# A hybrid decoder layer on eight cores: nineteen stream places, own-token norms in rows, three last products by column halves, fewer filler products

## The chip, the cores and the metric

One Trainium2 chip, 8 cores, one launch. All eight cores run the same program on rolled inputs; no core talks to another. The time is the device time of the slowest core in microseconds (us). TensorE multiplies (PE; its weight loads are PEld), VectorE is DVE, ScalarE is ACT, GpSimd is POOL, and SyncE (SP) issues nearly all DMAs.

## What is computed

One decoder layer on 512 tokens of width 1024: a first SwiGLU block, a token mixer, a second SwiGLU block, each behind an RMSNorm with shift and scale, and a last RMSNorm.

```python
mod = silu(c) @ w_ada + b_ada                 # 9 vectors of 1024
u = rms_norm(h, g_ffn1) * (1 + sc1) + sh1
h = h + 0.5 * gt1 * ((silu(u @ w1_gate) * (u @ w1_up)) @ w1_down)
u = rms_norm(h, g_mix) * (1 + sc2) + sh2
proj = u @ w_in                               # queries, keys, values, gates
y_a = nsa_attention(...)                      # compressed, selected and window branch
y_b = swa_sink_attention(...)
merged = sigmoid(gate_a) * (y_a @ w_up_a) + sigmoid(gate_b) * (y_b @ w_up_b)
h = h + gt2 * (merged @ w_out)
u = rms_norm(h, g_ffn2) * (1 + sc3) + sh3
h = h + 0.5 * gt3 * ((silu(u @ w2_gate) * (u @ w2_up)) @ w2_down)
return rms_norm(h, g_final)
```

## The kernel before

Every core computes the first block and the keys and values for all 512 tokens (its own 64 rolled to the end), since attention needs them; queries, mixer output and second block are computed for its own 64 tokens alone (`OWN`). Activations lie transposed in the first part: `hT` is 8 tiles of 128 features x 512 tokens. Order and waits are written out by hand: one instruction stream per engine, tied by semaphores.

**Opening.** The squares of `hT` are summed on DVE (`sum1`), PE sums over features (`ss1`, L1258), DVE makes the mean (L322), POOL the power -1/2 (L329), PE spreads it over partitions (L1264), DVE scales (`y`, L873). Between these steps `keep_busy` (L1251) issues filler products of the identity, 12 at first and 4, 4 and 3 more as the sums proceed (`WARM`, `WARM_STEPS`), 5 behind `ss1`, 6 behind the spread. DVE also multiplies the modulation weights row by row (`ada`, L854), 72 tiles that DMAs bring.

**First block.** 11 groups of gate/up products (L1285, L1299, L1200) and down products (L1219, L1237), three split products for each fp32 product; every weight is split by ACT (`split_hi`, L360) and DVE (`split_lo`, L364).

**Keys and values.** `keys` (L1327) for four key tiles, then the query projection Q (from the stream), then `keys` for the last tile `kb`, then `token_values` (L1355). The value weights are split early: ACT makes `v_w_hi` in one piece before the second norm and POOL `v_w_lo`.

**The stream.** From here all weights come as 57 blocks of 128 x 2048 fp32 (1 MB): Q 4, compression 4, merge gates 8, `UP` 4, `OUT` 4, gate/up of the second block `GU` 22, its down weights `DN` 11. `SLOTS = 16` places in SBUF take them in turn (`PLACE`); SP issues them in order (`load_place`, L526). The first 12 places wait for older tenants to leave, 4 more (10 to 13) for the key and value products; after that a block waits until PE has used the block before it in its place (`FREED_BY`). `project` (L1362) multiplies one or more blocks: the 64 tokens' column block is the stationary operand, the two halves of the output columns go to the two partition halves of one bank, so a result is 64 tokens x 2 halves as 128 rows.

**Mixer's end and own norms.** `UP` products, gates and their sum on DVE (L1145, L1148), transposes (L1514), `OUT` product into bank 6. Its rows are copied by ACT (L821), turned back to features x tokens by PE (L1526), added to `h_own` by DVE in eight steps (L1155), squared by ACT (L828), summed by PE in eight products (L1533), mean, power, spread over partitions by PE (L1536), scaled and shifted by DVE (L1172, L1174) into `u_own`. The second block runs in six chunks: `GU`, SiLU, product, transposes (L1548), `DN` into bank 6. After the last chunk the same steps (rows, turn, add, squares, sums, mean, power, spread) and the final gain give `out_T`, which one DMA stores.

Of the kernel before, what the change touches and what calls it, by code (L numbers as in the profile page):

```python
# [21 lines left out]
F32 = mybir.dt.float32  # L22
F32R = mybir.dt.float32r
I32 = mybir.dt.int32
ALU = mybir.AluOpType
# [32 lines left out]

V_G, V_SLOPE, V_SINK, V_FLAG = 72, 104, 108, 112
# [16 lines left out]
WARM = (12, 5, 6)  # L76
WARM_STEPS = {2: 4, 4: 4, 6: 3}
# [8 lines left out]
SLOTS = 16  # L86
EARLY = [14, 15]
# [23 lines left out]

PLACE, FREED_BY = EARLY + list(range(10)), [0] * (len(EARLY) + 10)
for _u in range(len(STREAM)):
    if _u == len(Q):
        PLACE += [10, 11, 12, 13]
        FREED_BY += [0] * 4
    PLACE.append(PLACE[_u])
    FREED_BY.append(_u + 1)
# [20 lines left out]
def allocate(nc, ctx):  # L139
# [44 lines left out]
    def parts(name, shape, raw_kb, hi_kb):  # L184
# [27 lines left out]
    k.vhi = at("v_w_hi", [P, DT, 3 * P], F32R, 130)  # L212
# [8 lines left out]
    k.norm2 = norm_buffers(k, 2, sq=142, total=122, xn=(124, 125, 126), u32=(127, 128, 129), ss=(2, 6), bc=(3, 7))  # L221
# [5 lines left out]
    k.blk = at("cmp_blocks", [P, 2, CMP_LEN // 2, KV, NCB], F32, 142)  # L227
# [7 lines left out]
           "kb": at("p_sliding", [P, PAIRS, 2 * P], F32, 130), "kc": at("p_cmp", [P, PAIRS, NCB], F32, 138)}  # L235
    k.pT = {"kw": at("pT_window", [P, KV, QT, 2 * P], F32, 32), "ks": at("pT_selected", [P, KV, QT, 2 * P], F32, 40),
            "kb": at("pT_sliding", [P, KV, 2, 2 * P], F32, 134), "kc": at("pT_cmp", [NCB, KV, 2 * P], F32, 138.5)}
    k.q = at("q_rows", [P, CH], F32, 124)
    k.y = at("y_T", [P, 2, REP, OWN], F32, 200)
    k.gm = at("merge_gates", [P, 2, HALF], F32, 142)  # L240
    k.mg = at("merge_parts", [P, 2, HALF], F32, 146)
# [3 lines left out]
    k.sq = at("own_squares", [P, DT, OWN], F32, 16)  # L245
    k.xn = at("own_xn", [P, DT, OWN], F32, 18)
    k.out = at("own_out", [P, DT, OWN], F32, 20)
    k.hg = at("own_h_gained", [P, DT, OWN], F32, 22)
# [5 lines left out]
              for j, kb in enumerate((74, 82, 90, 98, 58, 66, 106, 114, 150, 182, 158, 190, 166, 174, 206, 214))]  # L254
# [3 lines left out]
def norm_buffers(k, n, sq, total, xn, u32, ss, bc):  # L258

    s, at = Record(), k.at  # L260
    s.sq = at(f"sq{n}", [P, 4, T], F32, sq)
# [17 lines left out]
def norm_scalar_square(k, s, act, t, half=None):  # L279
    if t >= 4:  # L280
        act.wait_ge(s.s_sum, (half or 0) * (DT - 2) + max(1, t - 4))
    cols = tokens_of(half)
    k.nc.scalar.activation(s.sq[:, t % 4, cols], k.hT[:, t, cols], ACT.Square).then_inc(s.s_sq, 1)


def norm_sum(k, s, eng, builder, t, half=None):

    eng.wait_ge(s.s_sq, (half or 0) * DT + t + 1)
    if t > 1 or half:
        eng.wait_ge(s.s_sum, (half or 0) * (DT - 2) + t - 1)  # L290
    cols = tokens_of(half)
    builder.tensor_tensor(s.sum[:, cols], s.sq[:, 0, cols] if t == 1 else s.sum[:, cols], s.sq[:, t % 4, cols],
                          ALU.add).then_inc(s.s_sum, 1)


def norm_tensor_sums(k, s, pe, half=None):

    cols, h = tokens_of(half), half or 0
    for first, squares in ((True, s.sum[:, cols]), (False, s.sq[:, (DT - 1) % 4, cols])):
# [67 lines left out]
def build(nc, a):  # L367
    with ExitStack() as ctx:
# [34 lines left out]
        s_gx, s_th, s_ge, s_geT, s_geT_out = (S(x) for x in ("gelu_x", "gelu_tanh", "gelu", "gelu_turned",  # L403
                                                             "geluT_copied"))
        s_c2, s_c2_out = S("cmp_out"), S("cmp_copied")
# [10 lines left out]
        s_o_out, s_oT, s_h2 = S("out_copied"), S("out_turned"), S("h_after_mixer")  # L416
        s_sil2, s_hid2, s_hT2, s_hT2_out = (S(x) for x in ("f2_silu", "f2_hidden", "f2_turned", "f2_hiddenT"))
        s_d2_out, s_d2T, s_h3 = S("f2_down_copied"), S("f2_down_turned"), S("h_last")
        s_store = S("out_stored")

        s_own_sq, s_own_ss, s_own_mean, s_own_rstd, s_own_bc, s_own_u = (
            S(f"own_{x}") for x in ("sq", "ss", "mean", "rstd", "bc", "u"))
# [16 lines left out]
        LAST_BANKS = (4, 5, 6, 7, 0, 1)  # L439
        V_BANK = (2, 3, 7, 5)  # L440
# [49 lines left out]
        with nc.Block() as block:  # L490
            @block.sync
            def _(sp):
# [47 lines left out]
                for g in range(2, GROUPS):  # L540
# [19 lines left out]
                    elif g == 5:  # L560
                        sp.dma_start(k.vraw[:, :, :], a.wv).then_inc(s_kv_in, 16)
                    elif g == GLAST - 1:
                        for i in range(len(EARLY)):
                            load_place(i)
# [3 lines left out]
                for i in range(len(EARLY), len(STREAM)):  # L568
# [17 lines left out]
                sp.wait_ge(s_h3, 3)  # L586
                sp.dma_start(a.out.rearrange("(t p) n -> p t n", p=P), k.out[:, :, :]).then_inc(s_store, 16)
                sp.wait_ge(s_store, 16)

            @block.gpsimd  # L590
            def _(pool):
# [13 lines left out]
                pool.wait_ge(s_v_hi, 1)  # L605
                split_lo(G, k.vlo[:, :, :], k.vraw[:, :, :], k.vhi[:, :, :], s_v_lo)
# [13 lines left out]
                wide = lambda x: x.unsqueeze(2).to_broadcast([P, DT, OWN])  # L620
                pool.wait_ge(s_h2, 2)
                G.tensor_tensor(k.hg[:, :, :], k.ho[:, :, :], wide(k.gain[:, 2]), ALU.mult).then_inc(s_own_u, 1)
                norm_power(k, pool, k.mean[0:OWN, 0:1], k.rstd[0:OWN, 0:1], s_own_mean, 1, s_own_rstd)
                pool.wait_ge(s_h3, 2)
# [1043 lines left out]
```

## Time and profile before

| what | value |
|---|---|
| time, median of 3 runs | 581.86 us (581.45 to 597.1) |
| profiled execution, its own time | 579.86 us |
| its span on the slowest core (core 2) | 578.1 us; cores 571.9 to 578.1 |
| PE / PEld / DVE / ACT / POOL busy | 554.3 / 413.3 / 328.1 / 178.8 / 23.9 us |
| DMA | 139.9 MB, mean 242 GB/s |

Busy times are sums of the instructions' spans on one core; PE's matmuls overlap slightly, so a full PE is not PE at its peak. In the timeline and in the chain of waits a row reads: start, duration, engine and line, tile written and read, count, and in brackets the idle time ahead of it with what ended it. An fp32 product stands as two rows of PE.

### The profile page before, as it was taken

What the parts mean: (1) busy time and instruction counts of PE and PEld (TensorE: products, weight loads), DVE (VectorE), ACT (ScalarE), POOL (GpSimd) and SP (SyncE); (2) the same over time, 40 slices, a digit from 0 to 9 for tenths busy, and PEclk for the clock granted to TensorE, in tenths of its full rate; (3) what the DMA queues carried; (4) which work ended last, traced back from release to release, by engine and by line L of the source; (5) the groups of instructions that cost most, each with busy time, mean ns of one, the idle gap of its engine ahead of it and who ended that gap; (6) DMA issues with size and microseconds to landing.
All of it is one profiled execution on the core that took longest, in us unless ns stands there. A gap on an engine that the chain in (4) does not pass through costs nothing.

```text
span 578.1 us, 6909 instructions; the slowest of 8 cores (571.9 to 578.1 us)
## 1 busy us (share of the span) xinstructions
PE 554.3 (96%) x2828; PEld 413.3 (72%) x2828; DVE 328.1 (57%) x529; ACT 178.8 (31%) x276; POOL 23.9 (4%) x32
## 2 busy tenths in 40 slices
PE   6999999999999999999999999999999999799995
PEld 4888888887887878788888888899878443333342
DVE  3799894897567575757677668475532730110001
ACT  4322721223112222312221333436513773201011
POOL 0100000000000000000000000053200000100001
PEclk9899999999999999999999999999999999989998
DMA  8999949476665849266363663436199999999991
GB/s 217 340 336 327 317 150 302 176 218 219 185 233 207 285 181 325 112 200 237 111 253 110 254 219 136 155 146 242 50 311 368 322 342 334 339 337 339 341 354 50
DMA packets 28433, 139.90 MB, mean 242 GB/s; under 512 B 4337, under 2 KB 4721, under 8 KB 18418
## 3 DMA queue, kind: packets, MB, share of 16 engines
q1 hardware_dynamic: 28112, 139.34, 70.5%
q8 instruction: 22, 0.36, 0.3%
q10 hardware_dynamic: 290, 0.13, 0.1%
q14 instruction: 9, 0.07, 0.1%
HBM read 139.19 MB, written 0.26 MB: 241 GB/s over the span
## 4 chain that ended last, share of the span: by engine, by line
PE 79%; DMA 8%; DVE 5%; ACT 4%; issue 2%; POOL 1%; POOLq 0%; ACTq 0%; DVEq 0%
PE bank L1200 26%; PE bank L1362 15%; PE bank L1219 14%; PE bank L1285 7%; DMA f_raw_gu<-in_gu 7%; PE bank L1327 5%; PE bank L1355 2%; PE bank L1237 2%; PE bank L1251 2%; DMA identF<-in_ident 1%; ACT f_hi_gu L360 1%; PE bank L1299 1%; PE bank L1467 1%; DVE minus_max L1095 1%; DVE f_hid L903 1%
## 5 line engine op out<-in xcount | busy, mean ns | idle before, releaser
L1200 PE MATMUL bank<-u_hi,f_hi_gu 128*128 128x512 f32 x288 | 112.0, 389 | 0.0
L1200 PE MATMUL bank<-u_hi,f_lo_gu 128*128 128x512 f32 x288 | 112.0, 389 | 0.0
L1200 PE MATMUL bank<-u_lo,f_hi_gu 128*128 128x512 f32 x288 | 112.0, 389 | 0.0
L914 DVE SCALAR_TENSOR_TENSOR hT<-bank,gate,hT 128x512 f32<-128x512 f32 x80 | 57.5, 747 | 24.8 <-PE bank L1219 24.7
L1362 PE MATMUL bank<-stream_slot,u_own 128*64 128x512 f32 (+1 forms) x288 | 63.4, 589 | 1.0 <-DVE u_own L1174 1.0
L1200 PEld LDWEIGHTS bank<-u_hi,f_hi_gu 128*128 128x128 f32 x288 | 54.1, 188 | 11.3
L1200 PEld LDWEIGHTS bank<-u_hi,f_lo_gu 128*128 128x128 f32 x288 | 54.1, 188 | 11.2
L1200 PEld LDWEIGHTS bank<-u_lo,f_hi_gu 128*128 128x128 f32 x288 | 54.1, 188 | 11.2
L1219 PE MATMUL bank<-f_hid_hi,f_hi_dn 128*128 128x512 f32 x144 | 56.6, 393 | 3.5 <-DVE hT L914 3.4
L1219 PE MATMUL bank<-f_hid_hi,f_lo_dn 128*128 128x512 f32 x144 | 56.1, 389 | 0.0
L1219 PE MATMUL bank<-f_hid_lo,f_hi_dn 128*128 128x512 f32 x144 | 56.0, 389 | 0.0
L854 DVE SCALAR_TENSOR_TENSOR ada_extra<-ada_extra,c_broadcast 128x1024 f32<-128x1024 f32 x36 | 42.7, 1220 | 16.7 <-DMA ada_extra<-in_w_ada 16.6
L364 DVE TENSOR_TENSOR f_lo_gu<-f_raw_gu,f_hi_gu 128x2048 fp32r<-128x2048 f32 x18 | 41.1, 2286 | 16.5 <-ACT f_hi_gu L360 16.4
L360 ACT ACTIVATE f_hi_gu<-f_raw_gu 128x2048 fp32r<-128x2048 f32 x18 | 34.5, 1916 | 49.1 <-DMA f_raw_gu<-in_gu 49.0
L854 DVE SCALAR_TENSOR_TENSOR ada_ring<-ada_ring,c_broadcast 128x1024 f32<-128x1024 f32 x36 | 42.6, 1220 | 9.9 <-DMA ada_ring<-in_w_ada 9.9
L1362 PEld LDWEIGHTS bank<-stream_slot,u_own 128*64 128x64 f32 x288 | 20.4, 141 | 37.1 <-issue 34.5
L666 ACT ACTIVATE f_sil<-bank 128x512 f32<-128x512 f32 x22 | 13.1, 597 | 101.1 <-PE bank L1200 99.0
L670 ACT ACTIVATE f_hid_hi<-f_hid 128x512 fp32r<-128x512 f32 x22 | 13.8, 631 | 73.3 <-DVE f_hid L903 60.8
L1219 PEld LDWEIGHTS bank<-f_hid_hi,f_hi_dn 128*128 128x128 f32 x144 | 27.0, 188 | 11.2 <-DVE hT L914 5.6
L1182 DVE TENSOR_TENSOR f_hid<-f_sil,bank 64x512 f32<-64x512 f32 (+1 forms) x6 | 3.9, 645 | 53.1 <-ACT f_sil L838 53.1
L1219 PEld LDWEIGHTS bank<-f_hid_lo,f_hi_dn 128*128 128x128 f32 x144 | 27.0, 188 | 5.7
L1219 PEld LDWEIGHTS bank<-f_hid_hi,f_lo_dn 128*128 128x128 f32 x144 | 27.0, 188 | 5.4
(237 smaller groups left out, 759.7 us busy)
## 6 DMA issues: line engine op xcount, KB each, us to landing
stream_slot<-in_stream SPq DMA_DIRECT2D x57, 1024.0 KB, 12.5
ada_ring<-in_w_ada SPq DMA_DIRECT2D x36, 512.0 KB, 11.5
ada_extra<-in_w_ada SPq DMA_DIRECT2D x36, 512.0 KB, 12.6
f_raw_gu<-in_gu SPq DMA_DIRECT2D x18, 1024.0 KB, 7.1
f_raw_dn<-in_dn SPq DMA_DIRECT2D x18, 512.0 KB, 6.2
f_raw_first<-in_gu_first SPq DMA_DIRECT2D x8, 512.0 KB, 16.6
hT<-in_xT SPq DMA_DIRECT2D x4, 512.0 KB, 8.3
k_w_raw<-in_wk SPq DMA_DIRECT2D x1, 1536.0 KB, 10.5
```

The source lines that it names most:

```text
L360: k.nc.scalar.activation(hi, raw, ACT.Copy).then_inc(done, 1)
L364: builder.tensor_tensor(lo, raw, hi.bitcast(F32), ALU.subtract).then_inc(done, 1)
L666: A.activation(k.sil[:, s], gu_bank(g, s, 0)[:, :], ACT.Silu).then_inc(s_sil[s], 1)
L670: A.activation(k.hidh[:, g % 2 * 2 + s], k.hid[:, s], ACT.Copy).then_inc(s_hid_hi[s], 1)
L854: V.scalar_tensor_tensor(ada_weights(i), ada_weights(i), 1.0, k.cbc[:, :], ALU.mult, ALU.mult, accum_out=k.mod_raw[:, tile:tile + 1]).then ...
L914: V.scalar_tensor_tensor(k.hT[:, m], bank[4 + m % 4][:, :], k.gate[:, 0, m:m + 1], k.hT[:, m], ALU.mult, ALU.add).then_inc(s_bank, 1)
L1200: mm = M(out, w, x, start=(kt == 0 and j == 0), stop=(kt == DT - 1 and j == 2))
L1219: mm = M(bank[4 + m % 4][:, :], l, r, start=(s == 0 and j == 0), stop=(s == 1 and j == 2))
L1237: mm = M(bank[LAST_BANKS[u % len(LAST_BANKS)]][:, 0:HT], l, r, start=(s == 0 and j == 0), stop=(s == 1 and j == 2))
L1285: mm = M(gu_bank(f // 2, f % 2, part)[:, :], w, x, start=(kt == 0 and j == 0), stop=False)
L1327: mm = M(bank[i if i < 2 else i + 2][:, start:start + cols.stop - cols.start], w, x, start=(kt == 0 and j == 0), stop=(kt == DT - 1 and j ...
L1362: mm = M(out[h * OWN:(h + 1) * OWN, 0:n], x, w[:, h * n:(h + 1) * n], start=first, stop=last, skip_group_check=True)
```

## The change

- **Places.** `SLOTS` becomes 19 and the early places four: two are loaded as before, two more right behind, when the modulation tiles have left their room. 16 blocks instead of 12 need no used block; the last three places (12 to 14) wait for the values. `v_w_hi` now lies where three key weights lay, `sq2` is half as large, `p_sliding`, `p_cmp` and others move onto buffers that are done with.
- **Keys and values.** `v_w_hi` and `v_w_lo` are made in two halves after the fourth key product (ACT, then POOL behind the `u_own` copies), and `keys` for `kb` goes ahead of Q.
- **Opening.** Fillers 2, 4, 3 and 1 ahead of `ss1` (`WARM`, `WARM_STEPS`); DVE's mean goes ahead of the first `ada`.
- **Own norms in rows.** `own_rows` turns `h_own`, the two gates and the final gain into rows (eight products each, four times) that ACT copies out; DVE then multiplies and adds in rows, ACT squares with a sum along the row, PE adds the two partition halves with `own_pair`, and the scale goes per partition (ACT left half, DVE right half). For the second block four transposes and eight DVE steps give `u_own`; `project` waits for each of them.
- **Column halves.** `one_column_half` finishes the last products (second `UP`, last two blocks of `OUT`, last `DN`) left 256 columns first, then right, in banks of their own.
- **Output.** Rows, stored by two DMAs (ACT's queue left, SP's right).

```diff
-WARM = (12, 5, 6)
-WARM_STEPS = {2: 4, 4: 4, 6: 3}
+WARM = (2, 5, 6)
+WARM_STEPS = {2: 4, 4: 3, 6: 1}
-SLOTS = 16
-EARLY = [14, 15]
+SLOTS = 19
+EARLY = [15, 16, 17, 18]
...
+                    elif g == GLAST:
+                        sp.wait_ge(s_ada_used, len(ADA_ORDER))
+                        load_place(2)
+                        load_place(3)
...
+                    elif j == 9:
+                        sp.wait_ge(s_k, 4)
                     elif j == 10:
-                        sp.wait_ge(s_k, 4)
+                        sp.wait_ge(s_k, KTS)
                     elif j == 12:
-                        sp.wait_ge(s_k, KTS)
                         sp.wait_ge(s_v, QT)
...
+                act.wait_ge(s_k, 4)
+                for h in range(2):
+                    kts = slice(h * QT, (h + 1) * QT)
+                    split_hi(k, act, k.vhi[:, kts], k.vraw[:, kts], s_v_hi)
                 keys_out(2, "ks")
...
+                def own_squares(n):
+                    for h, cols in enumerate(row_halves):
+                        act.wait_ge(s_own_h, 3 * n + h + 2)
+                        A.activation(k.own_sq[:, cols], k.own_h[:, cols], ACT.Square,
+                                     accum_out=k.own_ss[:, h:h + 1]).then_inc(s_own_sq, 1)
+                act.wait_ge(s_own_rows, 2)
+                A.activation(k.own_gate[0][:, :], bank[0][:, :], ACT.Copy).then_inc(s_own_rows_out, 1)
+                own_squares(0)
                 A.activation(k.warm[:, :], k.ones[:, :], ACT.Silu)
+                act.wait_ge(s_own_rstd, 1)
+                A.activation(k.own_n[:, row_halves[0]], k.own_h[:, row_halves[0]], ACT.Copy, scale=k.rstd[:, 0:1])\
+                    .then_inc(s_own_n, 1)
...
+                def own_h(n, before, first, last, banks):
+                    wait_product(dve, first)
+                    V.tensor_tensor(k.own_t[:, :], bank[6][:, :], k.own_gate[n][:, :], ALU.mult).then_inc(s_own_gated, 1)
+                    dve.wait_ge(s_own_gated, 3 * n + 1)
+                    V.tensor_tensor(before[:, :], k.own_t[:, :], before[:, :], ALU.add).then_inc(s_own_h, 1)
+                    for c, cols in enumerate(row_halves):
+                        wait_columns(n + 2, c, last)
+                        if c == 0:
+                            dve.wait_ge(s_own_h, 3 * n + 1)
+                        V.tensor_tensor(k.own_t[:, cols], bank[banks[c]][:, 0:HALF // 2], k.own_gate[n][:, cols], ALU.mult)\
+                            .then_inc(s_own_gated, 1)
+                        dve.wait_ge(s_own_gated, 3 * n + c + 2)
+                        V.tensor_tensor(k.own_h[:, cols], k.own_t[:, cols], before[:, cols], ALU.add).then_inc(s_own_h, 1)
...
+                def one_column_half(c, out, names, xs, first=0):
+                    per = SLOT // D
+                    for i in range(first, len(xs)):
+                        w = weights(names[i // per])
+                        if c == 0:
+                            wait_weights(pe, names[i // per])
+                        for h in range(2):
+                            at = i % per * D + h * HALF + c * HALF // 2
+                            mm = M(out[h * OWN:(h + 1) * OWN, 0:HALF // 2], xs[i], w[:, at:at + HALF // 2], start=(i == first),
+                                   stop=(i == len(xs) - 1), skip_group_check=True)
+                        if c == 1 and i % per == per - 1:
+                            mm.then_inc(s_used, 1)
+                    if c == 0:
+                        mm.then_inc(s_columns, 1)
...
+                def own_rows(out, tile):
+                    for m in range(QT):
+                        for h in range(2):
+                            mm = M(out[h * OWN:(h + 1) * OWN, m * P:(m + 1) * P], tile(h * QT + m), k.idF[:, :], start=True,
+                                   stop=True, skip_group_check=True)
+                    mm.then_inc(s_own_rows, 1)
```

What stands in the rows of three places. First PE's opening, before: the sums `L1258` stand behind 23 fillers.

```order
L1245 MATMUL bank<-c_row,ones_row 128x512 x2
L1251 MATMUL bank<-identF 128x128 x23
L1258 MATMUL bank<-ones,sq_sum 128x1 x4
L1251 MATMUL bank<-identF 128x128 x5
L1264 MATMUL bank<-identF,rstd 128x128 x4
```

And after the change:

```order
L1291 MATMUL bank<-c_row,ones_row 128x512 x2
L1297 MATMUL bank<-identF 128x128 x10
L1304 MATMUL bank<-ones,sq_sum 128x1 x4
L1297 MATMUL bank<-identF 128x128 x5
L1310 MATMUL bank<-identF,rstd 128x128 x4
```

Thirteen fillers are gone from ahead of the sums; nothing else moved there. Second, SP's queue around the last group of the first block, before (the number in a stream slot's name is its place):

```order
L526 DMA stream_slot14_169<-in_stream 128x2048
L526 DMA stream_slot15_170<-in_stream 128x2048
L522 DMA f1_raw_dn_80<-in_dn1 128x1024 x2
L522 DMA f1_raw_dn_last_86<-in_dn1 128x1024 x2
L526 DMA stream_slot0_155<-in_stream 128x2048
```

And after:

```order
L537 DMA stream_slot15_178<-in_stream 128x2048
L537 DMA stream_slot16_179<-in_stream 128x2048
L533 DMA f1_raw_dn_80<-in_dn1 128x1024 x2
L537 DMA stream_slot17_180<-in_stream 128x2048
L537 DMA stream_slot18_181<-in_stream 128x2048
L533 DMA f1_raw_dn_last_86<-in_dn1 128x1024 x2
L537 DMA stream_slot0_163<-in_stream 128x2048
```

Two blocks now stand ahead of the last down weights. Third, PE from the `OUT` product to the second block's first product, before:

```order
L1362 MATMUL bank<-stream_slot_159,merged_T 64x512 x4
L1362 MATMUL bank<-stream_slot_160,merged_T 64x512 x4
L1526 MATMUL bank<-identF,rows_before_transpose 128x128 x4
L1533 MATMUL bank<-ones,own_squares 64x1 x8
L1536 MATMUL bank<-identF,rstd 128x64
L1362 MATMUL bank<-stream_slot_161,u_own 64x512 x4
```

And after (`own_normed_rows` are the 64 tokens' rows times the root, `gate` and `vec` the third gate and the final gain):

```order
L1421 MATMUL bank<-stream_slot_177,merged_T 64x256 x4
L1421 MATMUL bank<-stream_slot_163,merged_T 64x256 x4
L1421 MATMUL bank<-stream_slot_177,merged_T 64x256 x4
L1421 MATMUL bank<-stream_slot_163,merged_T 64x256 x4
L1609 MATMUL bank<-own_square_sums,own_token_pairs 128x1 x2
L1536 MATMUL bank<-identF,gate 64x128 x8
L1536 MATMUL bank<-identF,vec 64x128 x8
L1617 MATMUL bank<-identF,own_normed_rows 128x128 x4
L1408 MATMUL bank<-stream_slot_164,u_own 64x512 x4
```

The turn back to features before the norm and the spread are gone; sixteen products that make rows and four transposes stand behind the sums.

## Rows read from the trace of the kernel before

**Rows 1.** The page: engine busy time, and the granted PE clock in 40 slices.

```profile
PE 554.3 (96%) x2828; PEld 413.3 (72%) x2828; DVE 328.1 (57%) x529; ACT 178.8 (31%) x276; POOL 23.9 (4%) x32
PEclk9899999999999999999999999999999999989998
```

**Rows 2.** Windows: us, busy of PE PEld DVE ACT POOL, granted clock, DMA share, GB/s.

```profile
410.00:415.00 5.00, 5.00 (x44) 5.00 (x43) 1.86 (x5) 2.43 (x5) 1.50 (x4) 1.00 0.00 0
505.00:511.00 6.00, 5.03 (x14) 1.75 (x16) 1.60 (x4) 0.00 (x0) 0.00 (x0) 0.50 1.02 339
540.00:560.00 20.00, 20.00 (x104) 7.12 (x102) 1.38 (x2) 1.95 (x4) 0.00 (x0) 1.00 1.00 335
```

**Rows 3.** The stream's places: issues (ns, first and last start us) and landing times.

```profile
L526 SPq DMA_DIRECT2D stream_slot<-in_stream x57: 327/328/1849, 336.0 to 539.3; - x57
DMA to landing us min/median/max: 4.7/12.5/27.2
```

**Rows 4.** The chain of waits, its end: start us, us, what.

```profile
565.18 3.61 PE bank L1362 x16
...
574.37 0.69 DVE own_out L1187
```

**Rows 5.** The opening's timeline, PE and DVE.

```profile
9.27 7.08 PE L1251 MATMUL bank<-identF 128*128 128x128 f32 x46 [2.61 <-DMA identF<-in_ident]
12.97 1.49 DVE L920 TENSOR_TENSOR sq_sum<-sq_sum,sq 128x512 f32<-128x512 f32 x2 [0.19 <-ACT sq L643]
16.19 0.95 PE L1258 MATMUL bank<-ones,sq_sum 128*128 128x1 f32 x8
21.40 0.75 DVE L873 SCALAR_TENSOR_TENSOR y<-hT,gain,bank 128x512 f32<-128x512 f32 x1 [2.52 <-PE bank L1264]
```

**Rows 6.** Timeline of ACT and DVE and chain of PE, end of the first gate/up block.

```profile
51.87 1.23 DVE L854 SCALAR_TENSOR_TENSOR ada_extra<-ada_extra,c_broadcast 128x1024 f32<-128x1024 f32 x1 [0.61 <-DMA ada_extra<-in_w_ada]
68.20 0.58 ACT L666 ACTIVATE f_sil<-bank 128x512 f32<-128x512 f32 x1
69.81 21.76 PE bank L1200 x96
```

**Rows 7.** The chain, keys, queries and values; timeline of ACT and POOL for the split.

```profile
416.87 7.02 PE bank L1362 x32
423.89 3.07 PE bank L1327 x24
...
371.49 2.76 ACT L360 ACTIVATE v_w_hi<-v_w_raw 128x3072 fp32r<-128x3072 f32 x1
374.32 6.84 POOL L364 TENSOR_TENSOR v_w_lo<-v_w_raw,v_w_hi 128x3072 fp32r<-128x3072 f32 x1 [354.97 <-ACT v_w_hi L360]
```

**Rows 8.** PE's timeline where it waits for copies; chain rows of small PE products.

```profile
477.34 0.54 PE L1451 MATMUL bank<-identF,p_cmp 128*32 128x128 f32 x2 [0.28 <-ACT pT_sliding L480]
390.43 0.44 PE bank L316 x4
441.51 1.04 PE bank L1362 x32
```

**Rows 9.** The chain from `UP` to the second block.

```profile
490.70 0.75 DVE merge_parts L1145 x2
...
492.75 7.11 PE bank L1362 x32
...
504.16 0.56 POOL rstd L329
...
506.42 12.86 PE bank L1362 x48
```

**Rows 10.** ACT: exponentials with sums along the row (chain), a table load and its warmer (timeline).

```profile
468.91 2.08 ACT p_sliding L769 x8
503.24 1.28 ACT L832 ACT_TABLE_LOAD   x1
504.53 0.20 ACT L832 ACTIVATE table_warmer<-ones 128x1 f32<-128x1 f32 x1
```

More of the change, by code:

```diff
@@ L276, in tokens_of, with norm_scalar_square, norm_sum @@
     return slice(0, T) if half is None else slice(half * HT, (half + 1) * HT)
-def norm_scalar_square(k, s, act, t, half=None):
+def norm_scalar_square(k, s, act, t, half):
     if t >= 4:
-        act.wait_ge(s.s_sum, (half or 0) * (DT - 2) + max(1, t - 4))
-    cols = tokens_of(half)
[L283 to L292, printed above, removed]
+        act.wait_ge(s.s_sum, half * (DT - 2) + max(1, t - 4))
+    elif half and t < 3:
+        act.wait_ge(s.s_sum, t + 4)
+    elif half:
+        act.wait_ge(s.s_sqmm, 1)
+    k.nc.scalar.activation(s.sq[:, t % 4], k.hT[:, t, tokens_of(half)], ACT.Square).then_inc(s.s_sq, 1)
+def norm_sum(k, s, eng, builder, t, half):
+    eng.wait_ge(s.s_sq, half * DT + t + 1)
+    if t > 1 or half:
+        eng.wait_ge(s.s_sum, half * (DT - 2) + t - 1)
+    cols = tokens_of(half)
+    builder.tensor_tensor(s.sum[:, cols], s.sq[:, 0] if t == 1 else s.sum[:, cols], s.sq[:, t % 4],
                           ALU.add).then_inc(s.s_sum, 1)
@@ L298, in norm_tensor_sums @@
     cols, h = tokens_of(half), half or 0
-    for first, squares in ((True, s.sum[:, cols]), (False, s.sq[:, (DT - 1) % 4, cols])):
+    for first, squares in ((True, s.sum[:, cols]), (False, s.sq[:, (DT - 1) % 4])):
         if first:
@@ L805, in _ @@
                 pT_out("kc")
+                act.wait_ge(s_own_rows, 1)
+                A.activation(k.own_before[:, :], bank[1][:, :], ACT.Copy).then_inc(s_own_rows_out, 1)
                 for x in range(2):
@@ L842, in _ @@
                                  ACT.Copy).then_inc(s_hT2_out, 1)
-                rows_out(STREAM[-1], s_d2_out)
-                own_squares(s_h3)
+                own_squares(1)
+                act.wait_ge(s_own_rstd, 2)
+                act.wait_ge(s_own_hg, 1)
+                A.activation(k.own_out[:, row_halves[0]], k.own_n[:, row_halves[0]], ACT.Copy, scale=k.rstd[:, 0:1])\
+                    .then_inc(s_own_n, 1)
+                act.wait_ge(s_own_n, 3)
+                act.dma_start(a.out[:, row_halves[0]], k.own_out[:, row_halves[0]]).then_inc(s_store, 16)
             @block.vector
@@ L1160, in own_rstd @@
[L1160 to L1174 removed]
+                wait_product(dve, UP[0][-1])
@@ L1177, in _ @@
+                for t in range(DT):
+                    h, m = divmod(t, QT)
+                    if t in (0, 2):
+                        dve.wait_ge(s_own_turned, t // 2 + 1)
+                    V.tensor_scalar(k.uo[:, t], bank[m // 2 * 5][:, m * P + h * OWN:m * P + (h + 1) * OWN], k.gain[:, 2, t:t + 1],
+                                    k.mod[:, 6 * DT + t:6 * DT + t + 1], ALU.mult, ALU.add).then_inc(s_own_u, 1)
                 for c in range(CHUNKS):
@@ L1384, in _ @@
                 u_own = [k.uo[:, kt] for kt in range(DT)]
+                for kt in range(DT):
+                    keys(whole, kt, slice(SWA0, T))
                 pe.wait_ge(s_uo, DT)
                 project(bank[7], Q, u_own)
-                for kt in range(DT):
-                    keys(whole, kt, slice(SWA0, T))
-                pe.wait_ge(s_v_lo, 1)
+                pe.wait_ge(s_v_lo, 2)
                 token_values(0)
@@ new lines, in _, with turn_merged @@
+                pe.wait_ge(s_y_out, 2)
+                pe.wait_ge(s_gm_out, 2)
+                for c in range(2):
+                    one_column_half(c, bank[UP_BANKS[c]], UP[1], [k.y[:, 1, m] for m in range(REP)])
+                def turn_merged(h):
+                    pe.wait_ge(s_mg, 2 * h + 3)
+                    for m in range(2):
+                        cols = slice((2 * h + m) * P, (2 * h + m + 1) * P)
+                        mm = nc.tensor.transpose(bank[5 - h][:, m * P:(m + 1) * P], k.rows[:, cols], k.idF[:, :])
+                    mm.then_inc(s_mgT, 1)
@@ new lines, in _, with own_sums @@
+                turn_merged(0)
+                own_rows(bank[0], lambda t: wide(k.gate[:, 1, t:t + 1]))
+                turn_merged(1)
+                merged = [k.mgT[:, t % QT, t // QT] for t in OUT_ORDER]
+                pe.wait_ge(s_mgT_out, 1)
+                project(bank[6], OUT[0:2], merged[0:4])
+                pe.wait_ge(s_mgT_out, 2)
+                for c in range(2):
+                    one_column_half(c, bank[OUT_BANKS[c]], OUT, merged, 4)
+                def own_sums(n):
+                    for h in range(2):
+                        pe.wait_ge(s_own_sq, 2 * n + h + 1)
+                        mm = M(bank[1][:, 0:1], k.own_pair[:, :], k.own_ss[:, h:h + 1], start=(h == 0), stop=(h == 1))
+                    mm.then_inc(s_own_ss, 1)
```

272 lines of the change are left out of this document (129 added, 143 removed).

## The prediction

> **What bounds the kernel now.** I read the page's busy times first: PE is busy 554.3 of the span's 578.1 us, the next engine 328.1 [rows 1]. So there are about 24 us in which PE does nothing, and an edit off PE's path is worth nothing by itself. PE's own timeline has those gaps in four places: the opening, four short ones in the first block, the steps between the mixer's last products and the second block, and everything behind the last product. Then I asked what PE would meet if it came earlier. The stream's blocks are issued from 336.0 to 539.3 us and the last one, which is the longest on its way, lands 27.2 us later, at 566.5 [rows 3]. In the windows, DMA is full from about 420 to 566 us at 335 to 342 GB/s, about 3.1 us for 1 MB, and wholly idle at 410 to 415 [rows 2]: by then ten blocks lie in their places and no further place is free. The last block is the last down weights. PE works on it in the second half of the row that starts at 565.18 and takes 3.61 us [rows 4], so from 566.98. **PE has 0.5 us to spare against DMA at the end**: a PE that is faster in the mixer would wait there, unless the stream ends earlier too. That is why places and norms have to be weighed together.
>
> The sums are made against the profiled execution, 579.86 us: a span of 578.1 and 1.76 around it. The median of the three runs, 581.86, is 2.0 above it; I add these 2.0 at the end.
>
> **Opening.** The fillers of PE run without a break from 9.27 to 16.35; DVE has the last sum at 12.97 + 1.49 = 14.46, but PE takes it up at 16.19 [rows 5], 1.7 us late. With 10 of the 23 fillers, 13 x 0.308 us = 4.0 us less, PE is free at 14.5. Mean, power, spread and first `y` follow as before, and the mean no longer waits behind the first `ada`: `y` comes at 19.7 in place of 21.40. Not all of it arrives. In this stretch DVE already waits for a modulation tile (0.61 us, at 51.87), and what ACT and DVE make from landed data doesn't come earlier: the third group needs a SiLU that ends at 68.20 + 0.58 = 68.78, and PE comes for it at 69.81 [rows 6], 1.0 us later. I take **-1.0**, with bounds of -1.7 (that side moves too) and 0.
>
> **Keys and values: 0.** PE's order after 416.87 becomes `kb` 3.07, Q 7.02, values, the same sum as before [rows 7]. New is that the values wait for a split made late: ACT starts at 416.9, half of 2.76 us; POOL follows with 6.84 us for both halves [rows 7], so it is done at 425.2, and PE comes at 416.87 + 3.07 + 7.02 = 426.96. The cover is 1.8 us; without it every us of POOL's goes on the path (bounds 0 and +1). Behind ACT's split stand only the key copies, wanted two value products later. The waits added on DVE (for `h_own`, `u_own`) and in the second norm's squares end before the work ahead of them does; `p_sliding` waits for transposes that stand far ahead of it on PE. All 0.
>
> **Places.** The two extra early blocks stand on SP's queue ahead of the last down weights, but these wait for PE's last gate product, some 11 us later, and 2 x 3.1 us of loading are over by then: 0 there. Before, 47 blocks were still to load when the keys were done; now 45, so the last landing moves from 566.5 to 566.5 - 6.2 = 560.3. A gap could open, since places 12 to 14 wait for all values, which PE ends at 441.5 [rows 8]: from 417 on eight blocks are queued, 8 x 3.1 = 25 us, and they last until about 442 plus the start of the transfer. Bounds: 0 and +3 us of gap. By itself this gains nothing on the path; it gives PE room of 6 us.
>
> **Rows and column halves, ahead of the second block.** `own_rows` is eight fp32 products of 64 x 128. Nearest rows: two full products of 128 columns take 0.44 us, so 1.8 for eight; sixteen narrow ones in pairs take 1.04 us, so 0.5 for eight [rows 8]. A pair of 512 columns in `UP` costs 7.11 / 8 = 0.89 us, so four pairs of 128 columns 0.9; I take 0.95. The first one stands where PE waits for copies (0.28 us shown, 0.16 behind it) [rows 8]: **+0.6**. From `UP` to `OUT` PE needed 492.75 - 490.7 = 2.1 us [rows 9]; now DVE's product and sum of the left half hide under the right half, and PE does two transposes (0.36), `own_rows` (0.95) and two transposes: 1.7, **-0.4**. From `OUT`'s end, 499.86, to the second block at 506.42 it is 6.56 us [rows 9]. Now: DVE product and sum of 256 columns, 0.38 each [rows 9]; square with its sum 2.08 / 4 = 0.52 [rows 10]; two sums on PE 0.2; a mean of one column 0.2; power 0.56 [rows 9]; with semaphores 2.5 us. ACT's half of the scaling waits for the SiLU table load and its warmer, 1.28 + 0.20 [rows 10], until 2.9, and ends at 3.3. PE meanwhile makes two sets of rows (1.9 us, until about 3.6 to 3.9), then transposes, and DVE's first `u_own` starts the block at 4.65: **-1.9** (bounds 0, if `own_rows` takes twice as long, and -2.6).
>
> On that table load I weigh a rule. The row shows 1.28 us and the warmer starting 0.01 us behind it [rows 10]. The Trainium skill (ScalarE: Activation LUTs, section "What ACT_TABLE_LOAD costs") counts 1.28 us for the load and 1.38 us for a drain, 2.66 us per switch. By that page ACT's half would end near 4.7 and the term would be -0.9. The trace of before shows no such drain, and I go by the row.
>
> **The tail.** The last down product in halves costs the same columns, +0.1. Behind it before: 568.79 to 575.06, when DVE has the output [rows 4], 6.27 us. Now the rows of all but the last block are multiplied and added meanwhile (two steps of 512 columns, 1.49 us [rows 5]), which ends 0.3 us before PE does; left half 0.8, so DVE starts the right half 0.4 us late and ends it at 1.2; square 0.6, sums 0.3, mean 0.2, power 0.6, scaling 0.45 and semaphores: 3.6 us. **-2.7** (bounds -2 and -3.2, with the smaller stores).
>
> **Clock.** From 505 to 511 us PE was granted 0.50, the lower of its two levels, behind the sparse steps of the norm [rows 2]; PE lost about 2.4 us there. With `own_rows` the gap is shorter and fuller; I can't tell from the rows whether that is enough. I count 0, bounds +1 and -2.4.
>
> Sum: -1.0 + 0.6 - 0.4 - 1.9 + 0.1 - 2.7 = **-5.3**: 574.6 on the profile's scale, **576.5 us** on that of the median. DMA's check: PE then needs the last block at 566.98 - 2.7 + 0.1 = 564.4, and it lands at 560.3, or up to 3 later: still hidden.
>
> **Rivals.**
> - *The clock stays up at the second block.* For it: less than 4.7 us between dense products in place of 6.6, with some 3 us of work. Against: that work is short products. Time: 576.5 - 2.4 = 574.1. Chance 0.22.
> - *DMA takes over the end.* If the values come late or the rate falls, so that the last block lands after 564.4 or so; it would need over 4 us of gap. If the whole 6.2 us were lost (last landing 565.5, the opening's 1.0 alone), PE ends at 567.4 and with the shorter tail the gain is 4.1: 577.7. Chance 0.10.
> - *The table load holds ACT's half of the norm* for about 1 us more than the row shows: 577.5. Chance 0.06. This is what the page of the Trainium skill named above would make of it.
> - *The other side: the opening's clock.* Already before the page's second slice has 0.8 of the clock [rows 1]. With 13 fillers fewer PE may be at the lower level when the first gate/up products come. Each us at that level costs half a us; to lose the 5.3 us it needs over 10 us of it, while the low stretch at 505 to 511 lasts about 6. With 15 us of it: 7.5 lost, 581.86 - 5.3 + 7.5 = 584.1. Chance 0.05.
> - *The places do nothing* (the blocks come no earlier) is the second rival's end; all else as forecast.
>
> **How the numbers follow.** My forecast has 0.53, the rivals 0.22, 0.10, 0.06 and 0.05, the rest (all bounds on one side) 0.04. The forecast alone spans 574.5 to 579; with the rivals 1 to 3 and the bounds of opening and tail, **572.5 to 580** holds 8 in 10. Two per cent, 11.6 us, is about what a measurement of this kernel can tell from no change. All idle time of PE together is 24 us, so a gain of 11.6 is out of reach of nearly every case: faster 0.05. Slower by as much needs more than the fourth rival: 0.03. Within: 0.92.
>
> **What would show it.** In the changed kernel's profile: first `y` near 19.7 us and the first block's end about 1 us earlier; no wait of PE for `v_w_lo`; DMA idle only up to 417 and the last stream landing near 559; 4.5 to 4.8 us from `OUT`'s last product to the first of the second block; from the last product to the stores 3.6 us. The granted clock around 505 us decides the first rival. I am wrong if PE waits for a stream block in the second block, if the rows' products take twice 0.95 us, or if the granted clock is at the lower level when the first gate/up products run.

## The result, and the profile after it

The median of the changed kernel is 571.99 us, that of the kernel before, in the same comparison, 581.45 us: a ratio of 0.984, with an interval of 0.9826 to 0.9855. That is 9.5 us and inside the two per cent that count as the same; the forecast was 576.5 us and its range began at 572.5. In some executions some or all cores were slowed to a lower clock; the times below are those of the others, and a mean span is that over all cores that were not slowed so.

The profiled execution took 571.95 us, on a span of 570.1. The page's busy times and granted clock, to be held against [rows 1]:

```profile
PE 552.0 (97%) x2874; PEld 415.7 (73%) x2874; DVE 334.3 (59%) x534; ACT 181.1 (32%) x283; POOL 21.8 (4%) x31
PEclk9999999999999999999999999999999999999998
```

PE has 46 products more and is busy 2.3 us less. Of the clock's line only the tail is left below 9: the 8 of the 36th slice, the second block's start, is gone. (So is the 8 of the second slice, but on this core the clock's records begin only at 20.3 us, and the line counts the time ahead of them as full; more on that under the opening.) The windows show the second block's start too; their columns are those of [rows 2], and the second block starts at 503.69 here:

```profile
410.00:415.00 5.00, 5.00 (x44) 5.00 (x43) 0.98 (x3) 1.32 (x3) 0.98 (x2) 1.00 0.00 0
502.00:508.00 6.00, 5.69 (x40) 2.76 (x38) 2.23 (x9) 1.47 (x3) 0.00 (x0) 1.00 1.00 337
```

The stream, as in [rows 3]: the last block is issued 10 us earlier and is 3.5 us longer on its way, so it lands at 529.1 + 30.7 = 559.8.

```profile
L537 SPq DMA_DIRECT2D stream_slot<-in_stream x57: 327/328/1862, 334.9 to 529.1; - x57
DMA to landing us min/median/max: 5.0/14.4/30.7
```

The chain of waits from `UP` to the norm, which answers to [rows 9]:

```profile
490.20 0.37 PE bank L1594 x2
490.56 1.02 PE bank L1536 x16
491.59 0.37 PE bank L1594 x2
491.95 3.58 PE bank L1408 x16
495.54 3.48 PE bank L1421 x32
...
499.04 0.43 DVE own_gated_rows L1195
499.50 0.44 DVE own_h_rows L1198
499.96 0.52 ACT own_square_rows L837 x2
```

And the timeline of the same norm, on ACT and PE:

```profile
500.49 1.28 ACT L843 ACT_TABLE_LOAD   x1
500.83 1.09 PE L1536 MATMUL bank<-identF,gate 128*64 128x128 f32 x16
501.75 1.04 PE L1536 MATMUL bank<-identF,vec 128*64 128x128 f32 x16
501.78 0.20 ACT L843 ACTIVATE table_warmer<-ones 128x1 f32<-128x1 f32 x1
501.89 0.49 ACT L845 ACTIVATE own_normed_rows<-own_h_rows,rstd 128x256 f32<-128x256 f32 x1
502.73 0.66 PE L1617 MATMUL bank<-identF,own_normed_rows 128*128 128x128 f32 x4
503.69 1.51 PE L1408 MATMUL bank<-stream_slot,u_own 128*64 128x512 f32 x6 [0.31 <-DVE u_own L1213]
```

`OUT` ends at 499.02 and the second block starts 4.67 us later. For a table of the whole program I took, on each of the eight cores, the first start and the last end of the PE lines of each stretch; the numbers are means over the cores of the two first profiles, in us. The `UP` product itself, 6.9 us in both, is left out.

| stretch | before | after | difference | forecast |
|---|---|---|---|---|
| span's start to end of the first block | 389.3 | 387.6 | -1.7 | -1.0 |
| keys, queries, values | 49.2 | 49.2 | 0 | 0 |
| end of values to end of attention | 42.28 | 42.91 | +0.63 | +0.6 |
| end of `UP` to end of `OUT` | 9.19 | 8.80 | -0.39 | -0.4 |
| end of `OUT` to second block | 6.58 | 4.70 | -1.88 | -1.9 |
| second block | 62.51 | 60.02 | -2.49 | +0.1 |
| last product to end of span | 9.47 | 6.38 | -3.09 | -2.7 |

The differences add up to -8.9, that of the mean span (575.4 to 566.5). The three rows from the values to the second block came as worked out. The second block did not, and the first block and the tail had to be looked into.

### The profile page after: what moved, and what is told of

It is laid out like the page before. It is cut to its first block, busy times and chain, and to the rows that moved or that the text cites. A ratio compares the mean times of both kernels' runs of the same rounds, so it can differ in the third digit from the quotient of the medians.

```text
span 570.1 us, 7024 instructions; the slowest of 8 cores (563.5 to 570.1 us)
## 1 busy us (share of the span) xinstructions
PE 552.0 (97%) x2874; PEld 415.7 (73%) x2874; DVE 334.3 (59%) x534; ACT 181.1 (32%) x283; POOL 21.8 (4%) x31
## 4 chain that ended last, share of the span: by engine, by line
PE 71%; issue 13%; DMA 7%; DVE 4%; ACT 4%; SPq 0%; POOLq 0%; POOL 0%; DVEq 0%; ACTq 0%
PE bank L1246 29%; PE bank L1265 15%; PE bank L1331 7%; DMA f_raw_gu<-in_gu 5%; PE bank L1373 5%; PE bank L1408 4%; PE bank L1401 3%; PE bank L1283 2%; DMA hT<-in_xT 2%; PE bank L1421 1%; ACT f_hi_gu L370 1%; PE bank L1345 1%; PE bank L1530 1%; PE bank L1297 1%; DVE minus_max L1124 1%
## 5 line engine op out<-in xcount | busy, mean ns | idle before, releaser
L1408 PE MATMUL bank<-stream_slot,u_own 128*64 128x512 f32 (+1 forms) x288 | 61.0, 572 | 0.3 <-DVE u_own L1213 0.3
L374 DVE TENSOR_TENSOR f_lo_gu<-f_raw_gu,f_hi_gu 128x2048 fp32r<-128x2048 f32 x18 | 41.1, 2286 | 19.7 <-ACT f_hi_gu L370 19.7
L1265 PEld LDWEIGHTS bank<-f_hid_hi,f_hi_dn 128*128 128x128 f32 x144 | 27.0, 188 | 10.2 <-DVE hT L936 4.7
```

The source lines that it names most:

```text
L374: builder.tensor_tensor(lo, raw, hi.bitcast(F32), ALU.subtract).then_inc(done, 1)
L1265: mm = M(bank[4 + m % 4][:, :], l, r, start=(s == 0 and j == 0), stop=(s == 1 and j == 2))
L1408: mm = M(out[h * OWN:(h + 1) * OWN, 0:n], x, w[:, h * n:(h + 1) * n], start=first, stop=last, skip_group_check=True)
```

## Experiments

**What holds the clock at the second block.** Two things changed in that gap: it is 1.9 us shorter, and PE has two sets of rows to make in it. One run changes each alone. The first fills the long gap of the kernel before (two more fillers stand inside `own_norm`, behind the sums).

```diff
                 turn_rows(s_o_out, s_oT)
+                keep_busy(4)
                 own_norm(1)
+                keep_busy(3)
```

> The kernel before with nine filling products (0.31 us each) in PE's idle time between OUT and the second block, on another chip than the run named b_filled, where half a dozen clock changes of the whole chip lay over everything. Theory A (the sparse work lets the clock fall): half-clock stretch at the second block gone or halved from the 6.8 us of the kernel before, time 1.2 to 2.4 us shorter, 579 to 580. Theory B (the length of the gap alone): 6.8 us at half clock as before, time the same.

The windows 500 to 505 and 505 to 511 us, three of the cores (2, 3 and 6 in this order):

```profile
500.00:505.00 5.00, 4.05 (x30) 3.46 (x30) 2.40 (x11) 2.32 (x4) 1.59 (x2) 0.81 1.00 357
505.00:511.00 6.00, 6.00 (x19) 1.90 (x19) 0.53 (x2) 0.00 (x0) 0.00 (x0) 0.59 1.02 321
...
500.00:505.00 5.00, 5.00 (x19) 1.86 (x19) 1.25 (x4) 0.00 (x0) 0.00 (x0) 0.66 0.99 354
505.00:511.00 6.00, 6.00 (x30) 1.97 (x28) 0.69 (x1) 0.59 (x1) 0.00 (x0) 1.00 0.98 320
...
500.00:505.00 5.00, 4.82 (x26) 2.28 (x28) 1.60 (x4) 0.04 (x1) 0.02 (x1) 1.00 1.01 362
505.00:511.00 6.00, 6.00 (x32) 2.00 (x30) 0.69 (x1) 0.59 (x1) 0.00 (x0) 1.00 1.00 333
```

In the records the granted clock is at 0.50 for 6.8 us on one core, 3.4 us on five and not at all on two; that is 3.0 on the mean. In the first profile of the kernel before it is 6.8 us on all eight. So filling alone takes about half of it away. The time of this run can be read on four of the cores only (2 to 5), so theory A's 579 to 580 us is not tested. On these four the gap and the second block together take 69.3 us, as before (69.1). PE waited there for blocks of the stream, 0.4 to 1.7 us, which takes up a part of what the clock gives back; most on core 5 (550 to 566 us):

```profile
PE bank L1362 <- DMA stream_slot<-in_stream: 1.7, 2, 1.3
```

In the kernel before one core of the eight waited so, 0.5 us. This is the missing room against DMA that the prediction began with, seen in the kernel before itself.

The second run keeps the short gap of the changed kernel and empties it.

```diff
-                own_rows(bank[3], lambda t: wide(k.gate[:, 2, t:t + 1]))
-                own_rows(bank[7], lambda t: wide(k.vec[:, V_G + 3 * DT + t:V_G + 3 * DT + t + 1]))
                 pe.wait_ge(s_own_n, 2)
...
                             ready=None if c else s_own_u)
+                    if c == 0:
+                        own_rows(bank[1], lambda t: wide(k.gate[:, 2, t:t + 1]))
+                        own_rows(bank[7], lambda t: wide(k.vec[:, V_G + 3 * DT + t:V_G + 3 * DT + t + 1]))
```

> The changed kernel with its last two sets of rows (2.0 us of PE) moved out of the norm ahead of the second block, behind its first chunk's product. The gap stays about 4.7 us. Theory A (sparse work lets the clock fall): 3.4 to 6.8 us at half clock at the second block, time 2.0 + 1.7 to 3.4 above the changed kernel's 572, so 575.7 to 577.4. Theory B (length alone): the clock stays up, 574.

Windows of core 0, whose second block starts at 502.27:

```profile
499.00:503.00 4.00, 1.77 (x10) 1.11 (x12) 1.73 (x7) 2.22 (x5) 0.56 (x1) 1.00 0.98 346
503.00:507.00 4.00, 4.00 (x13) 1.38 (x11) 0.89 (x4) 0.00 (x0) 0.00 (x0) 0.57 1.02 338
```

All eight cores are at half the clock for 3.4 us; in the changed kernel none is. The run took 574.21 us (one execution), 2.2 above the changed kernel. The gap itself became 0.3 us shorter, and the block is 63.3 us long in place of 60.0. What the moved products take of that stands in PE's timeline of core 0:

```profile
510.86 1.07 PE L1536 MATMUL bank<-identF,gate 128*64 128x128 f32 x16
...
512.60 3.63 PE L1408 MATMUL bank<-stream_slot,u_own 128*64 128x512 f32 x16
```

From 510.86 to 512.60 it is 1.7 us, so 1.6 are the clock's; in sum +3.0 on the mean core (mean span 570.5 us, 3.2 above that of the changed kernel in its later runs below). The forecast of theory A, 575.7 or more, was too high in time, right in the clock. Together the two runs make a square: long and sparse 6.8 us at half the clock (3.4 to 10.2 in later profiles), long and filled 0 to 6.8, short and sparse 3.4, and short and filled 0, this on all 64 cores of the eight profiles at full clock that have this gap. Neither theory stands alone: length and filling each do about half. The short sparse gap also holds less small work than the long one, 1.4 us of products against 2.8, so its gain is not one of filling.

**Places.** The changed kernel with 16 places:

```diff
-EARLY = [15, 16, 17, 18]
+EARLY = [15, 16]
...
-        PLACE += [12, 13, 14]
+        PLACE += [12, 13]
```

> The changed kernel with 16 stream places (two early, twelve that the first block frees, two behind the values) in place of 19, on a chip whose TensorE runs at full clock for most of the span; in the run a_16places PE was slowed throughout, so that DMA could keep ahead of it. My theory: the last block lands near 566 on a span of 570, PE asks for it near 562: PE waits 3 to 5 us for blocks at the end of the second block, time 575 to 576.5. Rival (places do nothing): no wait, 572.

575.6 us (575.1 to 576.5). PE's waits on core 7, from 545 us on:

```profile
PE bank L1406 <- DMA stream_slot<-in_stream: 3.8, 5, 1.8
...
PE bank L1419 <- DMA stream_slot<-in_stream: 0.6, 1, 0.6
```

And the stream's places on that core:

```profile
L537 SPq DMA_DIRECT2D stream_slot<-in_stream x57: 327/328/3075, 333.7 to 533.6; - x57
DMA to landing us min/median/max: 4.9/12.7/32.4
```

The second block takes 64.8 us on the mean in place of 60.0, and the tail 5.7 in place of 6.4. The last block lands at 533.6 + 32.4 = 566.0, within 0.5 us of where it did before the change. What the three places do alone, in the kernel before, no run shows; without them 3.6 us of the 9.5 are lost to DMA.

**The tail.** The last down product undivided, in one bank:

```diff
-                for c in range(2):
-                    one_column_half(c, bank[DN_BANKS[c]], DN[-1], [k.hidT2[:, (CHUNKS - 1) % 2, f] for f in range(2)])
+                project(bank[DN_BANKS[0]], DN[-1], [k.hidT2[:, (CHUNKS - 1) % 2, f] for f in range(2)])
```

> The changed kernel with the last down product as one product of 512 columns in one bank, not two column halves in two banks; DVE still takes its two halves of columns one after the other, but both only behind the whole product. My theory (the halves bring DVE's left half ahead of PE's end, worth the left half's product and sum less the 0.1 of splitting): the stretch from the last product to the end grows from 6.4 by 0.4 to 0.9 us, time 572.4 to 572.9. Rival (DVE is the one that is late at the end, as it still adds the rows of the other blocks when the left half comes): growth of 0.2 or less.

571.9 to 573.2 us in four executions; the tail grows from 6.38 to 6.50 us only. The rival holds: DVE is late. In the changed kernel PE ends its last product at 563.72, and DVE's timeline there reads:

```profile
562.11 0.69 DVE L1188 TENSOR_TENSOR own_gated_rows<-bank,own_gate_rows 128x512 f32<-128x512 f32 x1 [3.09 <-PE bank L1408]
562.83 0.69 DVE L1190 TENSOR_TENSOR own_h_rows<-own_gated_rows,own_h_rows 128x512 f32<-128x512 f32 x1
563.63 0.42 DVE L1195 TENSOR_TENSOR own_gated_rows<-bank,own_gate_rows 128x256 f32<-128x256 f32 x1
564.09 0.42 DVE L1198 TENSOR_TENSOR own_h_rows<-own_gated_rows,own_h_rows 128x256 f32<-128x256 f32 x1
564.43 0.42 DVE L1195 TENSOR_TENSOR own_gated_rows<-bank,own_gate_rows 128x256 f32<-128x256 f32 x1
...
567.16 0.51 ACT L863 ACTIVATE own_out_rows<-own_normed_rows,rstd 128x256 f32<-128x256 f32 x1 [1.31 <-POOL rstd L339]
```

The right half is taken up at 564.43, 0.7 us behind PE. So the next version ends the sum in bank 6 one down block earlier and sends the last two blocks through the column halves:

```diff
-                                         HALF, c == 0 and f == 0, c == CHUNKS - 2 and f == n - 1)
+                                         HALF, c == 0 and f == 0, c == CHUNKS - 2 and f == n // 2 - 1)
...
+                for part in range(2):
+                    name = (DN[-2][1], DN[-1][0])[part]
...
+                    for c in range(2):
...
+                                mm = M(bank[DN_BANKS[c]][h * OWN:(h + 1) * OWN, 0:HALF // 2], x, w[:, at:at + HALF // 2],
```

> A version meant to be faster than the changed kernel: the rows of all blocks but the last two (in place of the last one) are summed in bank 6, and the last two down blocks go by column halves into banks 0 and 7, left and right of one block before the next. DVE multiplies and adds bank 6 about 1.9 us earlier. In the changed kernel's trace DVE takes up the left half 0.7 us after PE has it and the right half 0.7 us after PE's end. Theory: both waits vanish, 6.4 us from the last product to the end become 5.7, time 571.3. Rival: the left half, now ended only 0.5 us ahead of the right one, keeps DVE late by as much, and nothing is gained: 572.

```profile
560.08 0.69 DVE L1188 TENSOR_TENSOR own_gated_rows<-bank,own_gate_rows 128x512 f32<-128x512 f32 x1 [0.95 <-PE bank L1408]
...
563.88 0.42 DVE L1195 TENSOR_TENSOR own_gated_rows<-bank,own_gate_rows 128x256 f32<-128x256 f32 x1
```

PE ends at 563.83 here and DVE starts on the right half 0.05 us later. The tail is 5.68 us on every core, 0.7 shorter, and four executions took 570.15 to 571.67 us, median 571.3. It beats both kernels, the changed one by an amount that the times alone barely show.

One more edit on top of it puts the first set of rows ahead of the turns of `p_sliding`:

```diff
-                turn("kb")
                 pe.wait_ge(s_add, upto("kb"))
                 own_rows(bank[1], lambda t: k.ho[:, t])
+                turn("kb")
                 turn("kc")
```

> The version named early_rows with one more edit: the first set of rows (own part of h, bank 1) is made ahead of the turns of p_sliding instead of behind them, so that it fills the 0.69 us in which PE waits there for ACT's copy. Theory: the mixer becomes 0.3 to 0.5 us shorter (values' end to the end of attention 42.4 to 42.6 us in place of 42.9), time 570.8 to 571 with the 0.7 of early_rows. Rival: ACT's copies come later by as much as the turns do, the wait moves to the turns of p_cmp, and the mixer keeps its 42.9: 571.3.

573.2 us (572.8 to 575.6), where 570.8 to 571 was forecast; the ratio to the kernel before is 0.984 (0.9815 to 0.9866) on a chip where that one takes 583.2 us. The mixer keeps 42.85 us, so the rival holds: the wait for `pT_sliding` goes from 0.7 us once to 0.6 in two pieces.

**The opening.** Put alone into the kernel before, and taken alone out of the changed kernel:

```diff
-WARM = (12, 5, 6)
-WARM_STEPS = {2: 4, 4: 4, 6: 3}
+WARM = (2, 5, 6)
+WARM_STEPS = {2: 4, 4: 3, 6: 1}
...
+                dve.wait_ge(s_ss1, 1)
+                norm_mean(k, bank_ss1[:, 0:QT], k.mean[:, :], s_chain1)
                 dve.wait_ge(s_csil, 2)
                 ada(0)
```

> The kernel before with the changed opening alone (10 fillers, not 23; the mean ahead of the first modulation piece on DVE). My theory: first gate/up product 1.7 to 2 us earlier, 1.0 us of it left at the end of the first block, but in the second block PE meets the stream, which ends at 566.5 with 0.5 us to spare: 0.5 to 1.0 us shorter, 580.5 to 581. Rival 1: all of the 2 us arrives, 579.4. Rival 2: the time is the same, because the first block waits for landed data whatever the start.

580.4 and 580.5 us, where the kernel before took 578.5 on that chip (one execution). By the mean span it is 575.0 (42 cores) against 575.2 (54), each known to 0.3 or 0.4: nothing that can be told from zero.

> The changed kernel with the opening of the kernel before (23 fillers, the mean behind the first modulation piece). Here the stream lands some 4 us before PE asks for its last block, so DMA can't hide what the opening is worth. My theory: first gate/up product 1 to 1.7 us later, end of the first block 1.0 us later, time 573.0. Rival 1: nothing of it reaches the end of the first block, 572.0. Rival 2: all of it, 573.7.

572.7 us, ratio 0.9831 (0.9808 to 0.9855): no dearer than `combined` on the same chip, though that one has the shorter tail besides. That left the first row of the table open, so the changed kernel, its version with the old opening and the kernel before ran once more, on one chip.

> The changed kernel unaltered, for its mean span over all cores on the same chip as the next two. Theory 1 (the opening gives its 1.0 us): 8.1 to 9 us below the kernel before, 1.0 below the version with the old opening. Theory 2 (the opening gives nothing, what the first pair of profiles showed there was chance): 7.2 us below the kernel before, and level with the old opening.

> The changed kernel with the old opening. Theory 1: mean span over all cores 1.0 us above the changed kernel of the same call, end of the first block 1.0 later. Theory 2: within 0.4 us of it.

> The kernel before unaltered, profiled on the same chip. Mixer, norm, second block and tail as in its first profile (42.3, 6.6, 62.5 and 9.5 us on the mean over the cores). Theory 1: the end of the first block lies 1.0 us or more behind that of the changed kernel. Theory 2: within 0.5 us.

Mean spans: changed 567.2 us (46 cores), old opening 567.5 (44), before 575.0 (72, the runs that both were compared with). The first block ends at 388.7, 388.9 and 388.8 on the mean. Theory 2 holds in these runs: the opening is worth 0.3 us or nothing, with each mean known to about 0.3, in a stretch whose end differs by 5 to 7 us between the cores of one execution. PE's timelines tell why, core 0 of the changed kernel and then of the old opening:

```profile
15.15 1.87 PE L1304 MATMUL bank<-ones,sq_sum 128*128 128x1 f32 x8
16.88 2.48 PE L1297 MATMUL bank<-identF 128*128 128x128 f32 x10
19.30 2.08 PE L1310 MATMUL bank<-identF,rstd 128*128 128x128 f32 x8
23.14 0.47 PE L1331 MATMUL bank<-u_hi,f_hi_first 128*128 128x512 f32 x1
```

```profile
14.80 0.95 PE L1304 MATMUL bank<-ones,sq_sum 128*128 128x1 f32 x8
15.61 1.36 PE L1297 MATMUL bank<-identF 128*128 128x128 f32 x10
18.02 1.16 PE L1310 MATMUL bank<-identF,rstd 128*128 128x128 f32 x8 [1.04 <-POOL rstd L339]
20.94 0.47 PE L1331 MATMUL bank<-u_hi,f_hi_first 128*128 128x512 f32 x1 [0.43 <-ACT u_hi L686]
```

The same eight sums take 1.87 us against 0.95, the same five fillers 2.48 against 1.36. With 10 fillers the clock is granted in full only at 19.1 to 22.3 us on these eight cores; with 23, at 11.1 to 14.8 (two cores lose it once more for 3.4 us). What the missing fillers save, the others and the norm's own products give back.

The 1.7 of the first pair has the same cause turned round. In the first profile of the changed kernel seven of the eight cores had the full clock at 12.0 to 14.0 us (three lost it once more for 3.4 us); the first `y` came at 19.6 us on the mean over the cores, against 21.2 before, and the first block ended as much earlier. Core 1 of that profile:

```profile
14.70 1.05 PE L1304 MATMUL bank<-ones,sq_sum 128*128 128x1 f32 x8 [0.31 <-DVE sq_sum L942]
...
20.96 0.47 PE L1331 MATMUL bank<-u_hi,f_hi_first 128*128 128x512 f32 x1 [0.43 <-ACT u_hi L686]
```

Eight profiles at full clock have 10 fillers, 64 cores in all. On 31 of these cores the full clock came only at 19.1 to 23.7 us, and the first `y` at 21.0 us on the mean; 23 had it by 15 us and lost it once more (20.1), and ten had it by 15 us and kept it (19.3). With 23 fillers all 40 cores of five profiles had it by 15.2 us, some lost it once more, and the first `y` came at 20.9. So fewer fillers save up to 1.6 us where the clock comes early all the same, and nothing where it comes late. Which of the two it is differs between executions and cores; no run shows what decides it.

The second profile of the kernel before shows one thing more. The windows of its cores 1 and 0 at the turns of `p_cmp` and the products behind them:

```profile
474.00:482.00 8.00, 7.17 (x42) 3.97 (x44) 0.00 (x0) 4.54 (x11) 0.00 (x0) 0.79 1.00 338
```

```profile
471.00:479.00 8.00, 7.83 (x58) 3.96 (x60) 0.00 (x0) 4.28 (x10) 0.00 (x0) 1.00 1.02 345
```

On four of its eight cores the clock falls there for 3.4 us, and the stretch from values to the end of attention takes 43.9 to 44.0 us in place of 42.27. On none of the sixteen cores of the changed kernel's two profiles does it fall there; that kernel has a set of rows at that place. In the first profile of the kernel before it did not fall there either, and no run tried that place by itself, so it is not shown that the rows are what holds it.

The filled gap, the sparse gap, the opening alone and the 16 places had run before that on a chip where the kernel before took 638 us. Of these runs only the stretches at half the clock ahead of the second block are used, on the mean over the cores: 8.1 us long and sparse (the opening alone), 3.8 long and filled, 4.3 short and sparse, 0.9 short and filled (the 16 places). It is the same order.

## Why the prediction was right in its direction and 4.5 us off

Of the 4.5 us (576.5 against 571.99) 2.0 are the offset between profile and median. The other 2.6, on the profile's scale 574.6 against 571.95, are the second block's, 62.35 to 60.02 on the two profiled cores where +0.1 was forecast, and 0.3 of the tail.

- **Clock: "I count 0". This step failed.** The first rival came true: the second block is 2.49 us shorter on the mean core, where 2.4 was its price. I had named what speaks for it, the shorter and fuller gap, and gave it 0.22; the two runs show that each of the two does about half, so with both it came about. No row of the trace before could have told that, as the forecast says of itself; but with 2.5 us this was the largest miss of a single term.
- **"I add these 2.0 at the end". This failed too.** The changed kernel's profiled execution is at 571.95 and its median at 571.99, no offset at all. The kernel before varies more: its clock falls for 3.4, 6.8 or 10.2 us at places that execution and core decide, and the slowest core sets the time. On the mean core the gain is 7.8 us (567.2 against 575.0); the median of the slowest gained 9.5. (On the chip of `old_opening` the mean core gained 9.4 with the old opening, 568.6 against 578.0, so this gain differs between chips too.) That these falls of the clock make up the difference fits the rows of `before_again`, but is argued and not measured.
- **Opening, -1.0: mis-sized, -0.3 or nothing over many executions.** The fourth rival's mechanism, at a small size: on about half of the cores the clock comes up later with fewer fillers, mostly ahead of the first products and not, as I had it, during them. The first `y` of the profiled core came at 21.11 us, since that was the one core of eight whose clock was late; the mean over the eight was 19.6, as forecast (19.7), and there the first block ended 1.7 us earlier and not 1.0. That the term helped in the first pair at all was luck of that execution.
- **First set of rows +0.6, `UP` to `OUT` -0.4, `OUT` to the second block -1.9:** +0.63, -0.39, -1.88. A set took 1.02 to 1.09 us, not 0.95.
- **Table load.** ACT's warmer starts 0.01 us behind the load's 1.28, and the left half 0.11 later. The Trainium skill (ScalarE: Activation LUTs, "What ACT_TABLE_LOAD costs") counts 2.66 us for load and drain together; this trace, like [rows 10], shows the 1.28 alone, and the norm came out without a drain.
- **Tail, -2.7: -3.09.** From the last product to the output it was 567.67 - 563.72 = 3.95 us and not 3.6, because DVE was 0.7 late and not 0.4; the stores behind it fell from 3.0 to 2.4 us, which I had only in the bound.
- **Places: 0 by themselves, 6 us of room.** Last landing 559.8 against 560.3 forecast, no wait of PE; 16 places cost 3.6 us. The 0 was not tried alone. PE took up the last block at 561.82, so of the room 2.0 us were left, as against 4.1 by the forecast's own check, because PE came earlier than it had it. The second rival, DMA at the end, did not come.
- **Range.** Its low end, 572.5, was the clock rival less 1.6. Clock, tail and the offset went the same way together.

## What to carry to other kernels

When a norm between two dense blocks is made shorter, look at the granted clock behind it: here the clock was worth more than the shortened steps, and useful small products in the short gap took as much of the half-clock stretch away (3.4 us) as fillers did in the long one (3.8). Fillers ahead of the first dense block can be worth what they cost: look on every core and in more than one execution when the clock comes up. And before a gain in PE is counted, find out when the last transfer lands: with 16 places PE waited 2.9 to 4.5 us for blocks, more than the 2.5 that the second block had gained.

## What I had not expected of the hardware

The clock fell with no long idle time of PE: in the kernel before, the idle pieces between `OUT` and the second block are 0.5 to 1.5 us each, with small products between them, and 6.8 us at half the clock followed; with idle pieces of 1.2, 1.5 and 0.3 us and 1.4 us of products among them it was 3.4 us, in `sparse_gap`. And the same ten fillers brought the clock up at 12 us on one core and at 22 us on another. Five fillers at half the clock took 2.48 us against 1.36, and eight sums into one column 1.87 against 0.95.
